# Attention logits as two products of stacked halves in place of three, with the stacked operands laid out by transfers inside SBUF

**Profile.** How to read it: one execution, slowest core, us unless ns; L and a number is a source line. 1 busy time by engine, 2 the same in 40 slices (tenths; PEclk the granted TensorE clock), 3 DMA queues, 4 the chain that set the end, 5 groups by cost and what they waited for, 6 DMA issues and landing times. The chain is left out here.

```text
span 972.2 us, 17664 instructions
## 1 busy us (share of the span) xinstructions
PE 924.9 (95%) x6864; PEld 877.0 (90%) x6864; DVE 583.5 (60%) x1107; ACT 462.0 (48%) x889; POOL 340.0 (35%) x193
## 2 busy tenths in 40 slices
PE   4899999999999999999999999999999999999995
PEld 1688898899998999988888889999999999999995
DVE  5767559897975333243300589999999999200006
ACT  4655334556467555353333674544454547322121
POOL 2031005556363322134444241333333331544450
PEclk9899999999999999999999999999999999999998
DMA  9831013331421013157865501332222322222202
GB/s 364 316 126 49 8 67 97 104 108 62 124 91 68 23 56 128 62 215 278 313 215 177 181 1 44 113 105 87 88 88 91 112 90 90 64 86 90 91 30 98
DMA packets 35619, 111.84 MB, mean 115 GB/s; under 512 B 4240, under 2 KB 9360, under 8 KB 35280
## 3 DMA queue, kind: packets, MB, share of 16 engines
q1 hardware_dynamic: 31152, 102.48, 30.9%
q10 hardware_dynamic: 4112, 6.93, 1.9%
q0 software_dynamic: 272, 1.31, 0.3%
HBM read 100.38 MB, written 10.32 MB: 114 GB/s over the span
## 5 line engine op out<-in xcount | busy, mean ns | idle before, releaser
L1321 POOL TENSOR_TENSOR wlo<-raw,whi 128x1024 fp32r<-128x1024 f32 x53 | 133.1, 2511 | 229.4 <-ACT whi L888 220.1
L1983 PE MATMUL pj<-hh,whi 128*128 128x288 f32 x544 | 124.9, 311 | 5.5 <-ACT zs L969 2.5
L1983 PE MATMUL pj<-hh,wlo 128*128 128x288 f32 x544 | 117.2, 297 | 0.0
L1983 PE MATMUL pj<-hl,whi 128*128 128x288 f32 x544 | 117.0, 297 | 0.0
L1378 POOL TENSOR_TENSOR op_lo<-ssum,op_hi 128x512 fp32r<-128x512 f32 x40 | 53.8, 1366 | 148.5 <-PE pj L2237 131.8
L1983 PEld LDWEIGHTS pj<-hh,whi 128*128 128x128 f32 x544 | 87.4, 192 | 8.3 <-issue 3.5
L1983 PEld LDWEIGHTS pj<-hl,whi 128*128 128x128 f32 x544 | 88.2, 190 | 0.0
L1983 PEld LDWEIGHTS pj<-hh,wlo 128*128 128x128 f32 x544 | 88.1, 190 | 0.0
L1209 ACT ACTIVATE op_hi<-ssum 128x512 fp32r<-128x512 f32 x80 | 50.2, 628 | 72.1 <-DVE ssum L1712 54.4
L1921 DVE RECIPROCAL rstd<-rms 128x288 f32<-128x288 f32 x2 | 3.9, 1953 | 122.3 <-ACT rms L1143 122.3
L1387 POOL TENSOR_TENSOR dlo<-rawd,dhi 128x1408 fp32r<-128x1408 f32 x14 | 46.6, 3328 | 84.4 <-ACT dhi L1269 84.4
(11 more groups left out here) (300 smaller groups left out, 2797.0 us busy)
## 6 DMA issues: line engine op xcount, KB each, us to landing
raw<-in_w_s SPq DMA_DIRECT2D x54, 512.0 KB, 4.3
sraw<-in_w_s SPq DMA_DIRECT2D x40, 512.0 KB, 4.3
rawa<-in_w_ada SPq DMA_DIRECT2D x32, 512.0 KB, 6.1
rawd<-in_w_d SPq DMA_DIRECT2D x16, 704.0 KB, 4.1
raw<-in_w_ada SPq DMA_DIRECT2D x16, 512.0 KB, 10.2
g_raw<-gz ACTq DMA_DIRECT2D x16, 288.0 KB, 2.1
gate<-g_raw SPq DMA_DIRECT2D x8, 576.0 KB, 3.8
rawv<-in_w_v SPq DMA_DIRECT2D x8, 324.0 KB, 4.9
```

The lines of the kernel that those rows point to most:

```text
L1321: pool.tensor_tensor(rest, raw_of(c), whole.bitcast(F32), ALU.subtract).then_inc(w_lo, 1)
L1983: ins = mm(pj[tile % 2][:, h, 0:HALF], w[:, slot(c), b:b + P], x[:, kc, h * HALF:(h + 1) * HALF], start=(kc == first and w is whi and x is ...
```

**Starting point.**

- time, median of 3 (range): 974.53 us (973.52 to 974.74)
- profiled execution, span: 972.2 us
- TensorE matmul busy: 924.9 us (95%), 6864 matmuls
- VectorE busy: 583.5 us (60%)
- ScalarE busy: 462.0 us (48%)
- GpSimd busy: 340.0 us (35%)
- moved by DMA: 111.84 MB, mean 115 GB/s

**Computes.**

```python
s = jnp.einsum('bqhd,bld->bqhl', qi, ki)                       # indexer: 8 heads, one key
score = jnp.einsum('bqhl,bqh->bql', jax.nn.relu(s), wi) * IDX_SCALE
...
logits = jnp.einsum('bqkgd,bqjkd->bqkgj', qg, kg) * ATTN_SCALE     # branch A: 8 heads, 2 keys
...
logits = jnp.einsum('bqhcd,blhcd->bhcql', qb, kb) * ATTN_SCALE     # branch B: 4 heads, 2 maps
```

**Modification.** A query block's whole part and rest part of one head are stacked on the 128 partitions (2 x 32 channels of each), so that one matmul gives (whole + rest) x whole key, and a second, with the same stationary operand, gives (whole + rest) x rest key; the key's parts are held on both halves. ScalarE and VectorE write the parts of a block into a staging tile `tw`, without masks; eight transfers on SyncE's queue (`spread`, 32 partitions each) then copy them to where the logits read them: for a key block 32 x 2 x 832 values each, for a query block 32 x 576. The indexer's key is written in place. The matmuls wait for the transfers' semaphore. SyncE's loads now follow `SCHED` so that the transfers stand between them, and the store of `v_p` moves from GpSimd to ScalarE's queue.

```diff
-        qi_h, n = sb("qi_h", [P, 4, T], F32R, A0)
-        qi_l, n = sb("qi_l", [P, 4, T], F32R, n)
+        qi, n = sb("qi", [P, 4, 2, T], F32R, A0)
         oT, _ = sb("oT", [P, KC, T], F32, A0)
-        ki, e = sb("ki", [P, 2, 2, KEYS], F32R, n)
+        ki, _ = sb("ki", [P, 2, KEYS], F32R, n)
+        e = n + 2 * 2 * KEYS * 4
...
+        tw, n = sb("tw", [P, 2, 2, KEYS], F32R, n + T * 4)
...
         def kz_of(c):
             name, j = c
-            return ki if name == "ki" else (kz1 if name == "kb" and j % 2 else kz0)
+            return kz1 if name == "kb" and j % 2 else kz0
 
         def q_of(c):
             name, j = c
             if name == "qi":
-                return qi_h[:, j, :], qi_l[:, j, :]
-            t = q1 if j % 2 else q0
-            return t[:, 0, :], t[:, 1, :]
+                return qi[:, j, :, :]
+            return (q1 if j % 2 else q0)[:, :, :]
+
+        def wait_spread(eng, r):
+
+            eng.wait_ge(spread_in[r % 2], 16 * SPREADS * ((r + 1) // 2))
...
+            def spread(c):
+
+                name, r = CH[c], ROPE_AT[CH[c]]
+                sp.wait_ge(rope_hi, r + 1)
+                sp.wait_ge(rope_lo, r + 1)
+                rope_dst_free(sp, name)
+                for x in range(2):
+                    for m in range(2):
+                        own = slice(64 * x + 32 * m, 64 * x + 32 * m + 32)
+                        for y in range(2):
+                            to = slice(64 * x + 32 * y, 64 * x + 32 * y + 32)
+                            if name in KT_AT:
+                                dst, src = kz_of(name)[to, :, m, :], tw[own, r % 2, :, :]
+                            else:
+                                dst, src = q_of(name)[to, m, :], tw[own, r % 2, y ^ m, PAST:KEYS]
+                            sp.dma_start(dst.bitcast(F32), src.bitcast(F32)).then_inc(spread_in[r % 2], 16)
...
-            for c in range(RAW, C_OUT + 10):
+            def further(c):
...
-                if c - 2 > AT[KTILES[0]] and c - 2 < C_OUT and CH[c - 2] in KT_AT:
-                    load_keys(CH[c - 2])
+
+            for c in range(RAW, 2 * RAW):
+                further(c)
+            for s in SCHED:
+                if s[0] == "end":
+                    further(s[1] + 2 * RAW)
+                elif s[0] == "split":
+                    r = ROPE_AT[CH[s[1]]]
+                    if r:
+                        spread(s[1])
+                    if r + 2 < len(ROPES) and ROPES[r + 2] in KT_AT:
+                        load_keys(ROPES[r + 2])
+            for c in range(AT[("wo", 0)] + 2 * RAW, C_OUT + 10):
+                further(c)
...
                 act.wait_ge(rope_o, r + 1)
-                rope_dst_free(act, name)
+                if r >= 3:
+                    wait_spread(act, r - 2)
                 if name in KT_AT:
                     k = KT_AT[name]
                     act.dma_start(o["kT"][k], ro[:, r % 2, PAST:KEYS]).then_inc(k_out[k], 16)
                     act.wait_ge(cache_in[k], 16)
-                    dst = kz_of(name)
-                    for m in range(2):
-                        ins = act.activation(dst[:, 0, m, :], ro[:, r % 2, :], ACT.Copy, scale=hmask[:, m:m + 1])
-                    ins.then_inc(rope_hi, 1)
+                    dst = (tw[:, r % 2, :, :] if r else ki[:, :, :])[:, 0, :]
+                    act.activation(dst, ro[:, r % 2, :], ACT.Copy).then_inc(rope_hi, 1)
                 else:
-                    act.activation(q_of(name)[0], ro[:, r % 2, PAST:KEYS], ACT.Copy, scale=q_scale(name)).then_inc(rope_hi, 1)
+                    act.activation(tw[:, r % 2, 0, PAST:KEYS], ro[:, r % 2, PAST:KEYS], ACT.Copy, scale=q_scale(name))\
+                       .then_inc(rope_hi, 1)
...
                 v.wait_ge(rope_hi, r + 1)
                 if name in KT_AT:
-                    dst = kz_of(name)
-                    for m in range(2):
-                        ins = v.scalar_tensor_tensor(out=dst[:, 1, m, :], in0=ro[:, r % 2, :], scalar=hmask[:, m:m + 1],
-                                                     in1=dst[:, 0, m, :].bitcast(F32), op0=ALU.mult, op1=ALU.subtract)
-                    ins.then_inc(rope_lo, 1)
+                    dst = tw[:, r % 2, :, :] if r else ki[:, :, :]
+                    v.tensor_tensor(dst[:, 1, :], ro[:, r % 2, :], dst[:, 0, :].bitcast(F32), ALU.subtract).then_inc(rope_lo, 1)
                 else:
-                    qh, ql = q_of(name)
+                    qh, ql = tw[:, r % 2, 0, PAST:KEYS], tw[:, r % 2, 1, PAST:KEYS]
                     v.scalar_tensor_tensor(out=ql, in0=ro[:, r % 2, PAST:KEYS], scalar=q_scale(name), in1=qh.bitcast(F32),
                                            op0=ALU.mult, op1=ALU.subtract).then_inc(rope_lo, 1)
...
                     t, h = s[1], s[2]
                     if ix == 0:
-                        pe.wait_ge(rope_lo, N_KI)
+                        pe.wait_ge(rope_lo, 1)
+                        for r in range(N_KI - 2, N_KI):
+                            wait_spread(pe, r)
                     if ix >= 2:
                         pe.wait_ge(ix_relu, ix - 1)
                     j, m = divmod(h, 2)
-                    logits(pe, lg[:, ix % 2, 0:NMOV[t]], qi_h[:, j, :], qi_l[:, j, :], ki, m, t).then_inc(ix_full, 1)
+                    logits(pe, lg[:, ix % 2, 0:NMOV[t]], qi[:, j, m, :], ki, t).then_inc(ix_full, 1)
                     ix += 1
                 elif s[0] == "qk":
                     u = s[1]
@@ -2084,13 +2117,15 @@
                         pe.wait_ge(ix_relu, 32)
                     else:
                         pe.wait_ge(lg_read, u)
-                    pe.wait_ge(rope_lo, last_rope(g) + 1)
+                    if t == 4:
+                        wait_spread(pe, last_rope(g))
+                        wait_spread(pe, ROPE_AT[("kb", g) if diff else ("ka", 0)])
                     qt = q1 if g % 2 else q0
                     kt = (kz1 if g % 2 else kz0) if diff else kz0
                     for m in range(2):
                         if m and u:
                             pe.wait_ge(e_ready if unit(u - 1)[2] else mx_ready, u)
-                        ins = logits(pe, lg[:, m, 0:NMOV[t]], qt[:, 0, :], qt[:, 1, :], kt, m, t)
+                        ins = logits(pe, lg[:, m, 0:NMOV[t]], qt[:, m, :], kt[:, :, m, :], t)
                     ins.then_inc(qk_ready, 1)
...
-def logits(pe, dst, qh, ql, kt, m, t):
+def logits(pe, dst, q, kt, t):
 
     n = NMOV[t]
-    q, k = slice(QCOL[t], QCOL[t] + P), slice(KCOL[t], KCOL[t] + n)
-    pe.matmul(dst, qh[:, q], kt[:, 0, m, k], start=True, stop=False)
-    pe.matmul(dst, ql[:, q], kt[:, 0, m, k], start=False, stop=False)
-    return pe.matmul(dst, qh[:, q], kt[:, 1, m, k], start=False, stop=True)
+    cols, keys = slice(QCOL[t], QCOL[t] + P), slice(KCOL[t], KCOL[t] + n)
+    pe.matmul(dst, q[:, cols], kt[:, 0, keys], start=True, stop=False)
+    return pe.matmul(dst, q[:, cols], kt[:, 1, keys], start=False, stop=True)
```

More of the change, by code:

```diff
@@ L41 @@
 BW = 512
+SPREADS = 8
 TOPK_P, TOPK_S = min(256, NP_ // 4), min(256, (PAST + NS) // 4)
@@ L279, in build @@
         ct, _ = sb("ct", [P, KC, 2])
-        hmask, _ = sb("hmask", [P, 2])
         wis, _ = sb("wis", [P, 5, IH])
@@ L339, in build @@
         gz = [sb("gz0", [P, T], F32, n)[0], sb("gz1", [P, T], F32, off_gz1)[0]]
-        assert n + T * 4 <= nc.sbuf_usable_end, (n, nc.sbuf_usable_end)
+        assert off_gz1 + T * 4 <= e
+        tw, n = sb("tw", [P, 2, 2, KEYS], F32R, n + T * 4)
+        assert n <= nc.sbuf_usable_end, (n, nc.sbuf_usable_end)
         raw0, n = sb("raw0", [P, RAW0, 1024], F32, A0)
@@ L480, in build @@
         cache_in = [sem(f"cache_in{i}") for i in range(len(KTILES))]
+        spread_in = [sem(f"spread_in{i}") for i in range(2)]
         k_out = [sem(f"k_out{i}") for i in range(len(KTILES))]
@@ L894, in _ @@
             act.dma_start(ct[:, :, :], a["cT"]).then_inc(c_in, 16)
-            for dst, src in ((ident, "ident"), (bada, "bada"), (gains, "gains"), (lamv, "lamv"), (hmask, "hmask")):
+            for dst, src in ((ident, "ident"), (bada, "bada"), (gains, "gains"), (lamv, "lamv")):
                 act.dma_start(dst[...], a[src]).then_inc(misc_in, 16)
@@ L1050, in _ @@
                         act.dma_start(o["v_s"], vt[0:NS, 2, 0:VW]).then_inc(vs_out, 16)
+                    elif t == 1:
+                        act.dma_start(o["v_p"], vt[:, 3:7, 0:VW]).then_inc(vp_out, 16)
                 elif s[0] == "idx":
@@ L1336, in _ @@
                         lo(c + RING)
-                elif s[0] == "v" and s[1] == 1:
-                    pool.wait_ge(pj_act, taken(tile_of[("v", 1)], "A"))
-                    pool.dma_start(o["v_p"], vt[:, 3:7, 0:VW]).then_inc(vp_out, 16)
             for d in range(KC):
@@ L1437, in _ @@
                 v.tensor_tensor(acc0[:, :], acc0[:, :], sq0[:, kc, :], ALU.add).then_inc(acc_ready, 1)
-            v.wait_ge(misc_in, 16 * 5)
+            v.wait_ge(misc_in, 16 * 4)
```

(6 more changed lines are left out.)

**Estimate beforehand.** TensorE was taken to bound the kernel from 124 to 405 us. The terms -11 - 1 + 3 + 5 + 1 gave -3 us, so 971.5 us, with 962 to 983 in 8 of 10 cases.

**After the run.** Change in run time: +7.7%.

| | before | after |
|---|---|---|
| median of the runs (range) | 974.63 us (973.52 to 975.03), 4 runs | 1047.62 us (1043.57 to 1058.89), 4 runs |
| ratio to before, 95% interval | | 1.077 (1.0712 to 1.0829) |
| profiled execution: time, span | span 972.2 us | 1043.57 us, span 1041.8 us |
| TensorE matmul busy | 924.9 us (95%) | 925.2 us (89%) |
| matmuls | 6864 | 6752 |

The kernel became slower by 73 us, where 3 us less were forecast. 112 matmuls are gone, and 16 MB of transfers have come.

A forecast was written before the change was run, and what follows sets the result against it.

The forecast's parts named there:

- The latency of a block's transfers, put at 3 us: Before a query block is usable, eight transfers must land: 3 us for 590 KB, from 2.1 us for a plain 288 KB transfer.
- The slack, put at 1.5 to 2.5 us for seven groups: Query blocks after the first are split one unit before use; that slack leaves about 0.7 us lost at each, 5 together.
- I had called the key blocks hidden: Key blocks are split about three units early, so their transfers should be hidden; the 15 MB added fit beside the others.
- 3 + 5 + 1: Latency lost: 3 us at the first group, 5 at the other seven query blocks, 1 at the index stage's last query block.
- The way to the other side that the prediction named: Rest as close to use at all eight groups, transfers queued behind weight loads: 24 us lost, near 985; slower overall: 0.35.
- The gain, put at 12 us: Third products left out: about 11 us from the 80 of the attention logits, 1 us from the 32 of the index scores.
- The price of 0.13 us a matmul from a full window: Between 200 and 250 us TensorE is busy for all 50.00 us with 384 matmuls; that pitch prices the removed logits products.
- VectorE's lighter key split only buys slack: VectorE and ScalarE lose half of each key split (2.27 us a piece on VectorE); where TensorE is full, only slack.

**Why the prediction was wrong.**

The forecast was 3 us faster; the kernel became 73 us slower (974.63 to 1047.62 us). The main cause: the query blocks now come through transfers that start only when VectorE's rest is done, one unit before their use, and TensorE, which takes its list in order, waits for them at all eight groups and at the indexer. The nine waits sum to 70.5 us. From the rest to the first matmul the nine places took 82.8 us, and 9.0 in the kernel before: 73.8 us more, where the span grew by 69.6. Two runs that each shorten them move the time by about what they take away. With the query blocks split up to two units earlier the waits fell by 37.5 us and the time by 42 us (to 1005.35; the profiled span by 39.4); with two transfers for each block in place of eight, and the same bytes, the waits fell by 35.2 us and the time by 43 us (to 1004.78; the span by 39.9).

- **The latency of a block's transfers, put at 3 us: this step failed most.** I read it from a row of plain 288 KB transfers that land in 2.1 us each, and counted eight issues as almost nothing. One issue holds SyncE's sequencer for 0.59 us, and the next starts behind it: eight take 5.0 us, and the landing of the last adds 1.5 to 3.1 us. From the rest to the first matmul it is 6.5 to 8.1 us where nothing else stands in the list. The Trainium skill, in "Perfetto Trace Analysis", section "DMA Instruction — HWDGE (DVE, Sync)", says that the profiled time of such a transfer on the issuing queue runs until its descriptors are made and the sequencer is free for the next one, and that the movement of the data is not in it; the trace agrees, with 0.59 us in the queue's row beside 3.2 us from issue to landing.
- **The slack, put at 1.5 to 2.5 us for seven groups: too large.** In the trace before, the rest is done 0.2 to 1.95 us ahead of its first use at the eight groups, 0.98 us in the mean. I had only the first group's rows and guessed the others as better; they were nearly as tight.
- **What else is in the list: not counted.** SyncE takes its list in order. At the first and the fifth group the key block's eight transfers (7.0 to 7.4 us of issue) and a load or two stood ahead of the query's, and from the rest to the first matmul it took 13.5 and 14.3 us. At the indexer another query block's eight and two loads stood ahead, and it took 10.2 us. I had called the key blocks hidden. That is true of their own landing, not of the queries behind them.
- **Sum of the cost: 9 us forecast (3 + 5 + 1), 70.5 measured.** The way to the other side that the prediction named, eight stalls of 3 us and about 985 us, had the right mechanism in the main; its price was 24 us, and the eight groups' waits measured 61.5.
- **The gain, put at 12 us: too large as well.** With the third product alone taken out of the kernel before, and no transfers, the time fell by 4.9 us (ratio 0.9951, 0.9935 to 0.9966). The attention itself became 7.7 us shorter, 3.2 us of it by using up the slack ahead of the query blocks, but it began 2.6 us later: the index stage gained nothing, and the granted clock was 0.95 there, where it was 1.00. At two groups TensorE now came to the query before its rest was ready. With the transfers, none of this gain is left in the attention: from the first logits matmul of a group to the rest of the next query block it took 239.0 us in sum, and 238.9 in the kernel before (with the products alone taken out, 234.3). The price of 0.13 us a matmul from a full window is right only as long as nothing takes TensorE's place as the last to arrive.
- **That VectorE's lighter key split only buys slack: no run speaks against it.** The key's rest is one instruction in place of two, and TensorE waited for it in neither kernel.
- **The clock behind the waits: not in the sum.** After each of the eight groups' waits TensorE ran at a granted clock of 0.50 for some us: consecutive 512-column matmuls started 0.43 us apart, and 0.23 us apart in the trace before. With 20 matmuls without use ahead of each group's wait, the clock stayed at 1.00 at four of the eight groups, and the stretches from there to the next query block's rest, in the last group to the last logits matmul, were 1.3 to 2.6 us shorter. The time of that run, 1045.43 us (ratio 1.0703, 1.0668 to 1.0738), can't be told from the 1047.62 us without them (1.0712 to 1.0829). So the clock is the smaller part of the loss, about 2 us at a wait in single executions, beside 4.7 to 12.0 us of the wait itself.

**What to carry to other kernels.**

Before an operand is sent through a transfer on its way to the engine that binds, read the slack at its first use from the trace, at every use and not only the first, and set it against the number of issues times the time of one issue, plus the landing, plus whatever the same queue has ahead of it. A layout that takes many small transfers pays for their number: here two transfers of 128 partitions took a quarter of the issue time of eight of 32, with the same bytes (they left out the exchange of rows that this layout needs). And a matmul taken away is worth its busy time only up to the point where the next engine in the chain is the last one.

**What the runs showed of the hardware.**

- One issue on SyncE's queue took 0.59 us for 32 partitions of 2,304 bytes, and 0.60 us in the run with 128 partitions in one transfer. The landing grew only from 3.7 to 4.4 us (medians over all the staging transfers), and for the query blocks of the attention it was 3.2 and 2.9 us.
- The granted clock of TensorE after a wait, in windows of the kernel after around the seventh group, where TensorE stood still from 405.7 to 410.4 us:

```profile
408.00:410.00 2.00, 0.00 (x0) 0.00 (x0) 0.00 (x0) 0.00 (x0) 1.51 (x1) 0.57 0.46 111
410.00:412.00 2.00, 1.63 (x4) 1.38 (x5) 0.00 (x0) 0.00 (x0) 0.00 (x0) 0.50 0.58 225
412.00:414.00 2.00, 2.00 (x9) 1.80 (x9) 1.47 (x7) 0.42 (x2) 0.00 (x0) 0.50 0.13 45
414.00:416.00 2.00, 2.00 (x15) 2.00 (x14) 0.10 (x2) 1.37 (x4) 0.00 (x0) 0.73 0.00 0
416.00:418.00 2.00, 2.00 (x18) 1.95 (x16) 0.55 (x3) 0.28 (x1) 0.00 (x0) 1.00 0.00 0
```

The column behind the busy times of GpSimd is the granted clock. It is 0.50 (1.2 GHz) when the logits begin, after 4.7 us without a matmul, and back at 1.00 (2.4 GHz) by 416 us. The Trainium skill, in "TensorE: Matmul & The Clock Gate", section "Part 1: The HAM clock gate (the "warmup" mystery)", has the same two levels, 1.2 GHz after idling and 2.4 GHz at work; the windows and the 0.43 beside 0.23 us agree.
- VectorE's rest of a key block, one tensor_tensor of 832 elements with staging tile and source in SBUF, took 1.03 us at the first group, 3.15 to 3.23 us at the next three and 1.65 us at the fifth. What made the difference was not looked into.
